# Input tiles from normalised rows: 512-column products from the fifth tile of each stage on

### What is the reference?

```python
def rms_norm_2(x, g):
    y = xf * lax.rsqrt(jnp.mean(xf * xf, axis=-1, keepdims=True) + EPS)
    return (y * g.astype(jnp.float32)).astype(x.dtype)

def swiglu(h, w_in, w_out):
    g, u = jnp.split(h @ w_in, 2, axis=-1)
    return (jax.nn.silu(g) * u) @ w_out

def rglru_mixer(h, w_in, conv_w, conv_b, ...):
    gate, u = jnp.split(h @ w_in, 2, axis=-1)
    ...

    # second block, twice:
    hh = rms_norm_2(x, norm1_g[layer]) * (1.0 + sc1) + sh1
    ...
    hh = rms_norm_2(x, norm2_g[layer]) * (1.0 + sc2) + sh2
    x = x + g2 * swiglu(hh, ffn_w_in[layer], ffn_w_out[layer])
```

### What was edited?

For the tiles 4 and up of each stage (`NORMED = 4`) the rows are normalised and shifted beforehand. Once the root is there, GpSimd multiplies X by it into H, row by row; ScalarE makes the high part (gain as scale, shift as bias) and the full row, VectorE subtracts to get the low part, in three parts of 3, 3 and 2 rows that stand in the list of steps behind the tiles 1, 2 and 3. Low and high part lie side by side in H, 512 columns. Per row and half, TensorE does high weight x both parts in one product of 512 columns and low weight x high part in one of 256; the two halves of the bank are added afterwards: ScalarE copies the upper half of both banks to SBUF, VectorE adds the lower one. The shift column and its two copies go for these tiles.

```diff
@@ -39,6 +39,9 @@
 N_CMP = 15
 NSA_HEADS = 16
 CHUNK = 2048
+
+NORMED = 4
+NORM_PARTS = (range(0, 3), range(3, 6), range(6, KT))
 SLOTS, CYCLE, HOMES = 14, 12, 8
 
 MOD_BLOCKS, LAST_BLOCKS = 9, 6
@@ -170,11 +173,11 @@
     for c in range(4):
         s += [("settle_x", c), ("nsa_out", c), ("lift", 4, c)]
     s += lifted(4, ("ffn_in", 0))
-    s += [("ffn_in", 0, i) for i in range(FFN_T)] + [("ffn_end", 0)] + [("ffn_out", 0, j) for j in range(FFN_T // 2)]
+    s += in_tiles(("ffn_in", 0), 4, FFN_T) + [("ffn_end", 0)] + [("ffn_out", 0, j) for j in range(FFN_T // 2)]
     for p in range(4):
         s += [("ffn_add", 0, p), ("lift", 5, p)]
     s += lifted(5, ("rnn_in",))
-    s += [("rnn_in", i) for i in range(RNN_T)] + [("rnn_end",)]
+    s += in_tiles(("rnn_in",), 5, RNN_T) + [("rnn_end",)]
     for g, tiles in enumerate(RNN_GROUPS):
         s += [("rnn_gate", i) for i in tiles] + [("rnn_decay", g)]
         s += [("rnn_scan", i // 2) for i in tiles[::2]]
@@ -182,9 +185,14 @@
     for p in range(4):
         s += [("rnn_add", p), ("lift", 6, p)]
     s += lifted(6, ("ffn_in", 1))
-    s += [("ffn_in", 1, i) for i in range(FFN_T)] + [("ffn_end", 1)] + [("ffn_out", 1, j) for j in range(FFN_T // 2)]
+    s += in_tiles(("ffn_in", 1), 6, FFN_T) + [("ffn_end", 1)] + [("ffn_out", 1, j) for j in range(FFN_T // 2)]
     s += [("ffn_add", 1, p) for p in range(4)]
     return s
+
+
+def in_tiles(name, ni, n):
+
+    return [y for i in range(n) for y in [name + (i,)] + ([("normed", ni, i - 1)] if 1 <= i <= len(NORM_PARTS) else [])]
 
 
 def lifted(ni, name):
@@ -701,7 +710,7 @@
                      6: ("norm2", 8)}
 
         SHIFT2 = {3: 0, 4: 24, 5: 48, 6: 72}
-        H_COUNT = {0: 16, 3: 24}
+        H_COUNT = {0: 16, 3: 24, 4: 32, 5: 40, 6: 48}
 
         def split_slots(key):
 
@@ -726,6 +735,10 @@
         def in_no(x):
 
             return {("ffn_in", 0): 0, ("rnn_in",): FFN_T, ("ffn_in", 1): FFN_T + RNN_T}[x[:-1]] + x[-1] + 1
+
+        def copied_no(x):
+
+            return in_no(x) - NORMED * {("ffn_in", 0): 1, ("rnn_in",): 2, ("ffn_in", 1): 3}[x[:-1]]
 
         def squares_of(ni, p):
 
@@ -857,11 +870,20 @@
                                             mod_a[:, 2 * c, k:k + 1], mod[:, k, c:c + 1], ALU.mult,
                                             ALU.add).then_inc(h_scaled, 1)
 
+            def scale_rows(ni):
+
+                eng.wait_ge(norm_ready, ni - 3)
+                for k in range(KT):
+                    nc.gpsimd.tensor_tensor(H[:, k, 0:T], X[:, k, :], norm_t[:, 0, 0:T], ALU.mult).then_inc(h_scaled, 1)
+
+            scale_rows(4)
+            scale_rows(5)
             for n in range(RNN_T):
 
                 eng.wait_ge(emptied["act"], JOBS[("rnn_gate", n)].emptied)
                 eng.wait_ge(conv_ready, n + 1)
                 nc.gpsimd.tensor_tensor(inp[:, n, :], inp[:, n, :], u_c[:, n, :], ALU.mult).then_inc(rnn_gated, 1)
+            scale_rows(6)
 
 
         @block.tensor
@@ -903,9 +925,9 @@
                 pe.wait_ge(emptied[JOBS[name].engine], JOBS[name].emptied)
 
             def h_is(ni, k=KT - 1):
-                if ni == 3:
-
-                    pe.wait_ge(h_split, 16 + k + 1)
+                if ni >= 3:
+
+                    pe.wait_ge(h_split, H_COUNT[ni] - KT + k + 1)
                 else:
                     pe.wait_ge(h_ready, H_COUNT[ni])
 
@@ -952,6 +974,28 @@
                         mm3(b[j][:, 0:T + 2], (hi[:, k, n], lo[:, k, n]), (xa_hi[:, k, :], xa_lo[:, k, :]), k == 0,
                             k == KT - 1, job_done if j == 1 and k == KT - 1 else None)
                 owed[0] += 1
+
+            def normed_tiles(x):
+
+                hi, lo = split_chunk(x, 8)
+                begin(x)
+                b = [bank[JOBS[x].bank], bank[JOBS[x].bank + 1]]
+                for k in range(KT):
+                    if x[-1] == NORMED:
+
+                        h_is(NORM_BEFORE[x[:-1]], k)
+                    for j in range(2):
+                        n = slice(j * P, (j + 1) * P)
+                        mm(b[j][:, :], r(hi[:, k, n]), r(H[:, k, :]), k == 0, False, grouped=True)
+                        mm(b[j][:, 0:T], r(lo[:, k, n]), r(H_HI[:, k, :]), False, k == KT - 1,
+                           job_done if j == 1 and k == KT - 1 else None, True)
+                owed[0] += 1
+
+            def in_tiles(x):
+                if x[-1] >= NORMED:
+                    normed_tiles(x)
+                elif x[-1]:
+                    xa_tiles(x)
 
             def sum_part(ni, ks):
 
@@ -1642,6 +1684,14 @@
                     act.wait_ge(h_scaled, done + k + 1)
                     f(r(H_HI[:, k, :]), H[:, k, 0:T], ACT.Identity, bias=shift_of(ni, k)).then_inc(h_ready, 1)
 
+            def step_normed(ni, part):
+
+                for k in NORM_PARTS[part]:
+                    act.wait_ge(h_scaled, H_COUNT[ni] - KT + k + 1)
+                    f(r(H_HI[:, k, :]), H_LO[:, k, :], ACT.Identity, bias=shift_of(ni, k), scale=mod_a[:, ni, k:k + 1])
+                    f(H_LO[:, k, :], H_LO[:, k, :], ACT.Identity, bias=shift_of(ni, k),
+                      scale=mod_a[:, ni, k:k + 1]).then_inc(h_full, 1)
+
             def step_split(key):
                 c, before = CHUNK_NO[key], SPLIT_PLACE[key][1]
                 act.wait_ge(landed[slot_of(c)], 16 * landed_count(c))
@@ -1862,18 +1912,33 @@
                         o = f(pt[:, :, :, P:T], b[:, :].rearrange("p (k a b) -> p k a b", k=2, a=2), ACT.Copy)
                     takes(o, ("nsa_t", i, half))
 
+            def copy_halves(x, gate, up):
+
+                job(x)
+                f(gate, bank[JOBS[x].bank][:, T:2 * T], ACT.Copy)
+                f(up, bank[JOBS[x].bank + 1][:, T:2 * T], ACT.Copy).then_inc(half_copied, 1)
+
             def step_ffn_in(l, i):
+                if i >= NORMED:
+
+                    act.wait_ge(ffn_ready, FFN_T * l + i - 1)
+                    copy_halves(("ffn_in", l, i), ffn_g[:, i % 2, :], ffn_p[:, i % 2, :])
                 act.wait_ge(in_scaled, in_no(("ffn_in", l, i)))
-                f(ffn_g[:, i % 2, :], ffn_g[:, i % 2, :], ACT.Silu, bias=in_shift(i)[:, 0:1]).then_inc(ffn_silu, 1)
+                shift = in_shift(i)[:, 0:1] if i < NORMED else 0.0
+                f(ffn_g[:, i % 2, :], ffn_g[:, i % 2, :], ACT.Silu, bias=shift).then_inc(ffn_silu, 1)
 
             own = [0]
 
             def step_rnn_in(i):
+                if i >= NORMED:
+                    copy_halves(("rnn_in", i), gelu_g[:, i, :], u_in[:, i, 3:T + 3])
                 act.wait_ge(emptied["dve"], JOBS[("rnn_in", i)].emptied)
-                v = u_in[:, i, 3:T + 3]
-                f(v, v, ACT.Identity, bias=in_shift(i)[:, 1:2]).then_inc(act_step, 1)
-                own[0] += 1
-                f(gelu_g[:, i, :], gelu_g[:, i, :], ACT.Gelu_apprx_tanh, bias=in_shift(i)[:, 0:1])
+                if i < NORMED:
+                    v = u_in[:, i, 3:T + 3]
+                    f(v, v, ACT.Identity, bias=in_shift(i)[:, 1:2]).then_inc(act_step, 1)
+                    own[0] += 1
+                shift = in_shift(i)[:, 0:1] if i < NORMED else 0.0
+                f(gelu_g[:, i, :], gelu_g[:, i, :], ACT.Gelu_apprx_tanh, bias=shift)
                 act.wait_ge(act_step, own[0])
                 f(u_c[:, i, :], u_in[:, i, 0:T], ACT.Identity, bias=col("conv_b", i), scale=col("conv_w", i)).then_inc(u_ready, 1)
 
@@ -1913,7 +1978,7 @@
                      "cmp_st": step_cmp_st, "ngate_turn": step_ngate_turn,
                      "nsa_s": step_nsa_s, "nsa_t": step_nsa_t, "ffn_in": step_ffn_in, "rnn_in": step_rnn_in,
                      "rnn_gate": step_rnn_gate, "rnn_decay": step_rnn_decay, "rnn_scan": step_rnn_scan,
-                     "lift": step_lift, "root": step_root}
+                     "lift": step_lift, "normed": step_normed, "root": step_root}
             for name, *args in STEPS:
                 if name in parts:
                     parts[name](*args)
@@ -1981,7 +2046,13 @@
 
             def step_root(ni):
                 taken(("sum_sq", ni))
-                link(v.reciprocal(norm_t[:, 0, 0:T], norm_t[:, 1, 0:T]))
+                v.reciprocal(norm_t[:, 0, 0:T], norm_t[:, 1, 0:T]).then_inc(norm_ready, 1)
+                dve.wait_ge(norm_ready, ni - 3)
+
+            def step_normed(ni, part):
+                for k in NORM_PARTS[part]:
+                    dve.wait_ge(h_full, KT * (ni - 4) + k + 1)
+                    v.tensor_tensor(r(H_LO[:, k, :]), H_LO[:, k, :], r(H_HI[:, k, :]), ALU.subtract).then_inc(h_split, 1)
 
             def step_sum_sq_c():
                 b = job(("sum_sq_c",))
@@ -2486,6 +2557,11 @@
 
                 job(x)
                 b = [bank[JOBS[x].bank], bank[JOBS[x].bank + 1]]
+                if x[-1] >= NORMED:
+                    dve.wait_ge(half_copied, copied_no(x))
+                    v.tensor_tensor(gate, b[0][:, 0:T], gate, ALU.add).then_inc(in_scaled, 1)
+                    takes(v.tensor_tensor(up, b[1][:, 0:T], up, ALU.add), x)
```

(15 more changed lines are left out.)

### Where does the old version spend its time?

The page is one execution under the profiler, slowest core; times in us unless marked ns, Lnnn a source line. Parts: engine busy times, 40 slices in busy tenths (PEclk is TensorE's granted clock), DMA queues, the critical chain, the costliest instruction groups (busy, mean ns, idle before and its releaser), DMA issues.

```text
span 1626.6 us, 25706 instructions
## 1 busy us (share of the span) xinstructions
PE 1414.7 (87%) x10706; PEld 1079.6 (66%) x10706; DVE 798.2 (49%) x1327; ACT 543.5 (33%) x803; POOL 27.2 (2%) x35
## 2 busy tenths in 40 slices
PE   5999998999968775565665799999999999999999
PEld 3877785678943221121211586569999999999999
DVE  4443436766621100000000578657776476977753
ACT  3432125454311000000000443655333366754431
POOL 1100000000000000000000000000000001200000
PEclk8999999999979878777777799999999999999999
DMA  9855466646778999999999966844555444545520
GB/s 396 348 232 207 154 250 260 239 183 238 279 308 366 428 429 427 428 427 428 428 426 428 387 233 257 318 177 174 186 185 182 182 160 178 177 163 184 188 93 27
DMA packets 49275, 437.64 MB, mean 269 GB/s; under 512 B 5264, under 2 KB 7696, under 8 KB 8336
## 3 DMA queue, kind: packets, MB, share of 16 engines
q1 hardware_dynamic: 48160, 430.99, 66.9%
q10 hardware_dynamic: 1008, 5.09, 0.8%
HBM read 435.00 MB, written 1.05 MB: 268 GB/s over the span
## 4 chain that ended last, share of the span: by engine, by line
PE 67%; DMA 20%; DVE 6%; ACT 3%; issue 3%; PEld 0%; SPq 0%; PEldq 0%; ACTq 0%; DVEq 0%
PE bank L872 61%; DMA ring<-in_w 20%; PE bank L1286 3%; PE bank L876 2%; PE bank L1314 2%; ACT ring_r L1655 1%; DVE ring_end_r L2037 0%; DVE arena L2331 0%; DVE arena L2172 0%; DVE ring_r L2037 0%; DVE stat L2200 0%; ACT arena L1773 0%; ACT ring L1711 0%; DMA cols<-in_cols 0%; DVE ring L2221 0%
## 5 line engine op out<-in xcount | busy, mean ns | idle before, releaser
L872 PE MATMUL bank<-arena_r,ring_r 128*128 128x258 f32 (+1 forms) x4376 | 560.5, 283 | 4.5 <-DVE arena_r L2248 2.1
L872 PEld LDWEIGHTS bank<-arena_r,ring_r 128*128 128x128 f32 x4376 | 544.9, 190 | 6.3 <-DVE arena_r L2248 2.5
L2037 DVE TENSOR_TENSOR ring_r<-ring,ring_r 128x2048 fp32r<-128x2048 f32 (+1 forms) x104 | 237.1, 2282 | 149.2 <-ACT ring_r L1655 149.0
L1286 PE MATMUL bank<-ring,arena 128*32 128x512 f32 x960 | 160.4, 803 | 105.9 <-DMA ring<-in_w 104.1
L1655 ACT ACTIVATE ring_r<-ring 128x2048 fp32r<-128x2048 f32 (+1 forms) x104 | 197.3, 1899 | 108.0 <-PE bank L872 103.4
L872 PE MATMUL bank<-ring_r 128*128 128x256 f32 (+1 forms) x768 | 196.8, 325 | 9.0 <-DVE H_r L2006 5.0
L872 PE MATMUL bank<-H_r,ring_r 128*128 128x256 f32 (+1 forms) x752 | 176.4, 299 | 3.7 <-DVE H_r L1998 3.7
L1286 PEld LDWEIGHTS bank<-ring,arena 128*32 128x32 f32 x960 | 30.7, 129 | 220.8 <-DMA ring<-in_w 159.6
L872 PEld LDWEIGHTS bank<-ring_r 128*128 128x128 f32 x768 | 135.7, 194 | 30.9 <-issue 9.6
L872 PEld LDWEIGHTS bank<-H_r,ring_r 128*128 128x128 f32 x752 | 126.7, 196 | 9.4 <-issue 6.5
L2331 DVE TENSOR_TENSOR arena<-arena,bank 64x512 f32<-64x512 f32 x16 | 11.1, 691 | 245.5 <-ACT arena L1773 245.5
(11 more groups left out here) (325 smaller groups left out, 1403.5 us busy)
## 6 DMA issues: line engine op xcount, KB each, us to landing
ring<-in_w SPq DMA_DIRECT2D x91, 2048.0 KB, 25.5
ring<-in_w SPq DMA_DIRECT2D x163, 1024.0 KB, 4.9
ring_end<-in_w SPq DMA_DIRECT2D x47, 1024.0 KB, 4.8
arena_slot<-in_w SPq DMA_DIRECT2D x7, 1024.0 KB, 7.4
arena<-in_w SPq DMA_DIRECT2D x4, 1024.0 KB, 9.5
ring<-in_bias ACTq DMA_DIRECT2D x1, 2048.0 KB, 11.2
H<-in_w SPq DMA_DIRECT2D x2, 1024.0 KB, 11.9
ring_end<-in_w SPq DMA_DIRECT2D x1, 2048.0 KB, 20.7
```

The lines of the kernel that those rows point to most:

```text
L872: i = nc.tensor.matmul(o, lhsT, rhs, start=start, stop=stop, skip_group_check=grouped)
L1286: last = matmul(bank[0][32 * j:32 * j + 32, :], x_now(e, k), columns(slot_of(c), j, 512), start=k == 0, stop=k == KT - 1)
L2037: v.tensor_tensor(r(lo), lo, r(hi), ALU.subtract).then_inc(lo_ready, 1)
```

### How fast was the old version?

| | |
|---|---|
| median of 3 executions | 1626.85 us (1624.32 to 1627.22) |
| the profiled execution: its own time, its span | 1628.37 us, 1626.6 us |
| busy share: TensorE, weight load, VectorE, ScalarE, GpSimd | 87%, 66%, 49%, 33%, 2% |
| chain that ended last: TensorE, DMA, VectorE, ScalarE | 67%, 20%, 6%, 3% |
| 1150 to 1200 us (first feed-forward stage): TensorE, VectorE, ScalarE busy | 50.00, 37.65, 19.35 of 50.00 us |
| granted TensorE clock there | 1.00 |
| 1350 to 1400 us: GpSimd, 8 products of one row (128 x 256) | 9.19 us |

### Did it help?

Change in run time: +0.58%.

The changed kernel takes 1635.53 us (median of 6; 1634.44 to 1641.47) against 1627.37 us before: ratio 1.0058, 95% interval 1.0045 to 1.0071. It is slower by 8.2 us; its profiled execution took 1635.62 us, with a span of 1633.8 us.

A forecast was written before the change was run, and what follows sets the result against it. TensorE was taken to set the pace where the change acts, with ScalarE and VectorE late at stage starts. 1626.85 - 8.3 (fewer products) + 9 (waits for rows) = 1627.6 us, likely within 1621 to 1634.

The forecast's parts named there:

- a gain by fewer products: Feed-forward input and recurrent tiles: 16 fewer products each save 0.19 us a tile, over 43 tiles 8.3 us.
- waits at the start of each stage: TensorE waits for row 6 in tile 4: about 4 us per feed-forward stage, 1 us in the recurrent, together 9 us.
- When TensorE would want row 6: First feed-forward stage: tile 3 ends at 1135.1, row 6 is wanted six eighths of a tile later, at 1139.3.
- When the row would be there: First feed-forward stage: the last part of the rows has row 6 ready at about 1143.4, after tile 3's SiLU.
- A row pass: ScalarE at stage start: about 0.43 us each, six per part of three rows, adding 2.6 us to the loop.
- the forecast's times for the two turns: First feed-forward stage: tile 2's SiLU moves from 1130.93 to about 1133.8, tile 3's comes at about 1142.
- 5.55 us a tile: Changed tiles on TensorE: 16 products of 512 columns and 16 of 256 take 5.55 us, against 5.745 before.
- the 1618.5 us that the forecast named for rows that come in time: Stage starts: the loop has slack, rows come in time, 8.3 us stand; chance of faster by over 0.2%: 0.28.
- the two added copies fit beside the split: ScalarE, later tiles: two more copies a tile fit beside the weight split, so TensorE still sets the pace; no cost.
- 12 ns for each of the 16 products dropped from a tile: TensorE, changed tiles: only about 12 ns of fixed time per dropped product goes, 0.19 us a tile.

### Why was the prediction wrong?

The forecast was 1627.6 us, level with before, within 1621 to 1634; measured were 1635.53 us. It was the sum of a gain by fewer products (8.3 us) and of waits at the start of each stage (9 us). Both mechanisms were there. The step that failed is the price of the late rows: the waits were sized too small (11.4 us instead of 9), and the low clock at which TensorE works after a long wait, 2.9 us by one measure and 3.9 by another, was put at nothing.

**The main cause** is that the row passes stand inside a round that was running late there. ScalarE splits a tile's weights, VectorE makes the lower half, only then empties a tile's banks, then SiLU and the next split follow. It starts late, since it waits for the root. In the kernel before, a turn took 5.14 us against 5.75 us of a tile on TensorE, so that it caught up. Six row passes ahead of each split lengthened a turn to 8.1 us. So the last rows were late, and TensorE stood 5.1 us in each feed-forward stage and 1.1 us in the recurrent one, 11.4 us in all. Two measurements show it. With the same work, and the first two of the three parts of the rows put behind the splits instead of ahead of them in the feed-forward stages, the turn was 6.2 us, the waits for rows 3.6 us, and the kernel took 1626.68 us, about 9 us less than the changed one (6.9 us of it within the three stages, in the profiled executions). With the rows made at the same places but used by nobody, the kernel still took 1634.53 us against 1626.74 before: the late evacuations left TensorE without a free bank for 5.3 us, and behind one of these waits its granted clock was 0.50 for 3.4 us.

**The waits, 9 us forecast, 11.4 measured.** When TensorE would want row 6 was right: six eighths into tile 4, at 1138.15 (forecast 1139.3; up to this stage the profile ran 1.2 us ahead of the one before). When the row would be there was 1.0 us too early: forecast 1143.4, measured 1143.23 in the profile that ran 1.2 us ahead. Half of that was there before the first row pass: VectorE's first lower half took 2.78 us instead of 2.29 while GpSimd made its rows (below), a term that the forecast did not have. The other half lies behind tile 3's SiLU, from whose start it took 1.95 us until row 6 was done, where the forecast left 1.4. A row pass was priced at 0.43 us after passes with one per-partition operand, two of which took 0.91 us; the new passes have two, scale and bias, and follow each other after 0.49 us. The Trainium skill, "ScalarE: Activation LUTs", section "What ACT_TABLE_LOAD costs", says that each such operand adds about 93 ns to a pass; the trace agrees, with 0.59 us for a row pass and 0.38 us for the copy that has none. For the twelve passes of the two turns this came to 0.7 us, and by luck the forecast's times for the two turns were longer than its own prices by as much: 2.6 us more than 5.14 a turn give tile 2's SiLU at 1133.5 and tile 3's at 1141.3, not 1133.8 and 1142.

**The clock, not in the sum.** In each of the two long waits the granted clock fell to 0.50, and the rest of tile 4 and part of tile 5 ran at the lower level, for about 5.0 and 2.9 us. Counted at half speed that is 3.9 us, an estimate. Filling the waits with products that nobody uses kept the clock at 1.00 and brought tile 5's end 1.9 us forward in the first feed-forward stage and 1.0 in the second, 2.9 us. In the first stage most of it went again, as every later tile then took 5.653 us instead of 5.547; the stages became 0.2 and 1.0 us shorter, and the median (1634.99 us) can't be told from the changed kernel's. So keeping the clock up by itself gave about 1 us back.

**The gain, 8.3 us forecast, 7.8 measured, and not to be relied on.** 512 and 256 columns were taken to need 5.55 us a tile. In the feed-forward stages of the changed kernel it was 5.547, in the recurrent one 5.653: 36 x 0.198 + 7 x 0.092 = 7.8 us. But with the parts put behind the splits all three stages took 5.653 us a tile, and with the products alone, no rows made and nothing to wait for, 5.626: a gain of 0.09 to 0.12 us a tile, about half of the forecast. So the 1618.5 us that the forecast named for rows that come in time were not reached either: the products alone took 1623.14 us, 0.25% less than before.

**The books.** The three stages together grew by 8.5 us. Waits 11.4, low clock 3.9, gain -7.8 make 7.5 us of them, or 6.5 with the 2.9 us for the clock that the filled waits gave. The other 1.0 to 2.0 us are not assigned to anything.

**That the two added copies fit beside the split** was right: ScalarE stood about 2.1 us ahead of each tile's end in the steady state.

### What carries over to other kernels?

Before work is put on an engine that is half idle, look which round of waits it stands in where it is put: here a place ahead of a split cost about 9 us against a place behind it, at equal work. Price the start of a stage on its own, with the turn of the slowest round there against the time of a tile. And price a product from rows of the same mix in the same stage: the forecast counted on 12 ns for each of the 16 products dropped from a tile, 0.19 us, and one and the same stream varied by 0.106 us a tile.

### What did the hardware show that was not expected?

- The same stream of 32 products a tile (512 and 256 columns in turn, granted clock 1.00) held one of two speeds to the end of a stage: 5.547 or 5.653 us a tile, 6.6 ns apart per pair of products. The changed kernel had 5.547 in both feed-forward stages, behind a wait of 5 us and a stretch with the clock at 0.50, and 5.653 in the recurrent stage between them. With the waits filled it had 5.653 in the first and 5.547 in the last, with the clock at 1.00 throughout; so the fall of the clock is not needed for the faster one. What sets it stayed open.
- How long TensorE stood did not by itself tell whether its clock fell. In the kernel that makes the rows but doesn't use them it stood 2.1 us in each feed-forward stage for the same bank: in the first the granted clock stayed at 1.00, in the second it was 0.50 from about 0.7 us after the wait, for 3.4 us.
- The time of a product is larger than columns alone explain. 258 columns at 2.4 GHz are 107.5 ns, and one started every 119.7 ns. The Trainium skill, "TensorE: Matmul & The Clock Gate", section "Wait — 56ns, not 53.3ns?", states about 2.5 ns above the columns for back-to-back products; here, with weights loaded for each product, it was 12.2 ns, and the measurement decides.
- Some of VectorE's operations took longer while GpSimd worked on the rows, 8 products in 7.85 us. In the timeline of the changed kernel, the first lower half fell into that time and took 2.78 us, the next one, after it, 2.29; in the kernel before, where GpSimd does nothing then, the first took 2.29 too:

```profile
1118.91 7.85 POOL L877 TENSOR_TENSOR H<-X,norm_t 128x256 f32<-128x256 f32 x8 [1071.10 <-DVE norm_t L2049]
...
1121.81 2.78 DVE L2108 TENSOR_TENSOR ring_end_r<-ring_end,ring_r 128x2048 fp32r<-128x2048 f32 x1 [2.06 <-ACT ring_r L1705]
...
1125.31 0.86 DVE L2583 SCALAR_TENSOR_TENSOR arena<-arena,stat 128x256 f32<-128x256 f32 x1
1126.20 0.71 DVE L2586 CAST arena_r<-arena 128x256 fp32r<-128x256 f32 x1
```

  The multiply of line 2583 took 0.48 us one tile later, the cast 0.29. The two evacuations between them, with one input in PSUM, took 0.41 us each, as they did later (0.42). The Trainium skill, "GPSIMD Engine Reference", section "1. Specifications", says that GpSimd contends for SBUF with VectorE instructions that have two SBUF inputs or run in a two-port mode. That agrees with the lower half and the multiply, which read two tiles in SBUF, and with the evacuations; in which mode the cast ran, no row shows, and no run here took GpSimd's share away alone.
